# Norm sums: squares and convolution groups added on VectorE ahead of fewer ones-matmuls

## The diff under test

In the output projections `sumsq` is replaced by `sumsq_dve`: ScalarE squares the first slice into a float32 accumulator, VectorE adds the squares of the following ones, the last add writes bf16, and one ones-matmul of a tile stands where eight stood. The sums at the kernel's start keep `sumsq`. In the convolution VectorE adds values and squares of the groups pairwise and then by fours, and two ones-matmuls stand behind every fourth group instead of behind each. The row buffers of the layer norm move to another place.

```diff
+    A = tmp("acc", 4096, 512)
...
+    def sumsq_dve(t, d, w):
+        q = t % 2
+        b = 6 + q
+        ACB = SQ[3]
+        X = XT[q][d]
+        if d == 0:
+            s.op("act", lambda h: h.activation(out=A.v[:, 0:w], in_=X.v[:, 0:w], func=AF.Square), reads=[X.key], writes=[A.key])
+            return lambda: None
+        S = SQ[d % 3]
+        s.op("act", lambda h: h.activation(out=S.v[:, 0:w], in_=X.v[:, 0:w], func=AF.Square), reads=[X.key], writes=[S.key])
+        if d < 7:
+            s.op("dve", lambda h: h.tensor_tensor(out=A.v[:, 0:w], in0=A.v[:, 0:w], in1=S.v[:, 0:w], op=ALU.add), reads=[S.key, A.key], writes=[A.key])
+            return lambda: None
+        s.op("dve", lambda h: h.tensor_tensor(out=ACB.v[:, 0:w], in0=A.v[:, 0:w], in1=S.v[:, 0:w], op=ALU.add), reads=[S.key, A.key], writes=[ACB.key])
+        return lambda: s.op("pe", lambda h: h.matmul(bank(b)[:, 0:w], lhsT=onesb, rhs=ACB.v[:, 0:w], start=True, stop=True),
+                            reads=["onesb", ACB.key], writes=bk(b))
...
-                st = sumsq(t, d, w)
+                st = sumsq_dve(t, d, w)
...
-        SQC = [Buf("sqc%d" % i, NRM_o + i * 135, YPH, True) for i in range(6)]
-        LM = [Buf("lm%d" % i, NRM_o + 810 + i * YPH, YPH) for i in range(2)]
+        SQC = [Buf("sqc%d" % i, NRM_o + i * 135, YPH, True) for i in range(8)]
+        PY = [tmp("py%d" % i, 4312 + i * 135, YPH, True) for i in range(3)] + [Buf("py3", NRM_o + 1080, YPH, True)]
+        LM = [xsb("lm%d" % i, 2160 + i * YPH, YPH) for i in range(2)]
...
-                q = SQC[nsc[0] % 6]
-                nsc[0] += 1
+                q = SQC[g]
                 s.op("dve", lambda h, y=y, q=q: h.tensor_tensor(out=q.v, in0=y, in1=y, op=ALU.mult), reads=["yp.%d.%d" % (c, g)], writes=[q.key])
-
-                def st(c=c, g=g, y=y, q=q):
-                    def f2(h):
-                        h.matmul(bank(6)[:, 0:YPH], lhsT=bones, rhs=y, start=(c == 0 and g == 0), stop=(c == 15 and g == 7))
-                        return h.matmul(bank(7)[:, 0:YPH], lhsT=bones, rhs=q.v, start=(c == 0 and g == 0), stop=(c == 15 and g == 7))
-                    s.op("pe", f2, reads=["cst", "yp.%d.%d" % (c, g), q.key], writes=bk(6, 7))
-                defer(3, st)
+                if g % 2 == 1:
+                    y0 = YS[:, c, (g - 1) * YPH:g * YPH]
+                    q0 = SQC[g - 1]
+                    P = PY[g // 2]
+                    s.op("dve", lambda h, y=y, y0=y0, P=P: h.tensor_tensor(out=P.v, in0=y0, in1=y, op=ALU.add), reads=["yp.%d.%d" % (c, g - 1), "yp.%d.%d" % (c, g)], writes=[P.key])
+                    s.op("dve", lambda h, q=q, q0=q0: h.tensor_tensor(out=q0.v, in0=q0.v, in1=q.v, op=ALU.add), reads=[q.key, q0.key], writes=[q0.key])
+                if g % 4 == 3:
+                    P0, P1 = PY[g // 2 - 1], PY[g // 2]
+                    q0, q1 = SQC[g - 3], SQC[g - 1]
+                    s.op("dve", lambda h, P0=P0, P1=P1: h.tensor_tensor(out=P0.v, in0=P0.v, in1=P1.v, op=ALU.add), reads=[P0.key, P1.key], writes=[P0.key])
+                    s.op("dve", lambda h, q0=q0, q1=q1: h.tensor_tensor(out=q0.v, in0=q0.v, in1=q1.v, op=ALU.add), reads=[q0.key, q1.key], writes=[q0.key])
+
+                    def st(c=c, g=g, P0=P0, q0=q0):
+                        def f2(h):
+                            h.matmul(bank(6)[:, 0:YPH], lhsT=bones, rhs=P0.v, start=(c == 0 and g == 3), stop=(c == 15 and g == 7))
+                            return h.matmul(bank(7)[:, 0:YPH], lhsT=bones, rhs=q0.v, start=(c == 0 and g == 3), stop=(c == 15 and g == 7))
+                        s.op("pe", f2, reads=["cst", P0.key, q0.key], writes=bk(6, 7))
+                    defer(3, st)
```

More of the change, by code:

```diff
@@ L920, in build_more @@
                     build(*build_q.pop(0))
-        nsc = [0]
         def conv(c):
```

## The computation

```python
def rms_norm(x, g):
    y = xf * lax.rsqrt(jnp.mean(xf * xf, axis=-1, keepdims=True) + EPS)
    return (y * g)
...
for i in range(DEPTH):
    shift, scale, gate = ada_modulation(c, w_ada[i], b_ada[i])
    h = rms_norm(x, g_norm[i]) * (1.0 + scale) + shift
    ...
    elif kind == 2:
        a, ag, z = jnp.split(jnp.einsum('bsd,de->bse', h, w_in_c), 3, axis=-1)
        glu = a * jax.nn.sigmoid(ag)
        ext, conv_c_new = with_history(glu, hist_c, CCONV_W - 1)
        y = causal_depthwise_conv(ext, w_conv_c) + b_conv_c
        y = jax.nn.silu(layer_norm(y, ln_c_g, ln_c_b))
        out = jnp.einsum('bse,ed->bsd', y * jax.nn.silu(z), w_out_c)
    ...
    x = x + gate * out
return rms_norm(x, g_final), ...
```

## Baseline

| | |
|---|---|
| three runs | 2365.78, 2369.69, 2367.87 us |
| profiled execution | 2366.21 us |
| its span (slowest of 8 cores) | 2364.4 us |
| TensorE busy | 2123.2 us (90%) |
| VectorE busy | 1304.7 us (55%) |
| ScalarE busy | 715.5 us (30%) |
| chain that ended last | TensorE 73%, VectorE 10%, DMA 6% |
| ones-matmuls of the RMS norms (L521) | 200, busy 72.6 us |

### Its profile

One profiled execution on the slowest core, in us unless ns is written; L12 is line 12 of the kernel. 1 busy time (PEld: TensorE's weight loads), 2 busy tenths in 40 slices (PEclk: granted clock), 3 DMA queues, 4 the chain that ended last, 5 costly groups with the idle time before them and its releaser, 6 DMA issues.

```text
span 2364.4 us, 38679 instructions; the slowest of 8 cores (2350.3 to 2364.4 us)
## 1 busy us (share of the span) xinstructions
PE 2123.2 (90%) x12651; PEld 1168.9 (49%) x12651; DVE 1304.7 (55%) x2565; ACT 715.5 (30%) x1237; POOL 197.6 (8%) x373
## 2 busy tenths in 40 slices
PE   1296799999989999999999899999788999999997
PEld 0042355555545555555554465556344544555553
DVE  1366566323466666666445454544674457776545
ACT  1631133333331111111243232223454443332121
POOL 2000210110011111110001100000000010000000
PEclk9598899999999999999999999999899999999999
DMA  9500362663452333332356644543466372022334
GB/s 188 137 14 5 47 101 33 127 105 84 141 108 46 57 57 56 58 57 43 109 161 136 122 83 92 112 84 81 121 147 185 123 159 38 2 46 46 90 97 140
DMA packets 145091, 215.04 MB, mean 91 GB/s; under 512 B 16800, under 2 KB 85408, under 8 KB 144160
## 3 DMA queue, kind: packets, MB, share of 16 engines
q0 software_dynamic: 50544, 96.00, 25.7%
q1 hardware_dynamic: 94352, 116.56, 16.1%
HBM read 255.07 MB, written 53.43 MB: 130 GB/s over the span
## 4 chain that ended last, share of the span: by engine, by line
PE 73%; DVE 10%; DMA 6%; issue 5%; ACT 4%; POOL 1%; DVEq 0%; ACTq 0%; SPq 0%; POOLq 0%
PE ps L468 50%; PE ps L611 16%; PE ps L935 3%; DVE big L527 2%; DVE big L733 2%; PE ps L521 2%; DMA big<-ybuf 2%; DMA big<-w_ada 2%; DVE big L531 1%; DMA ybuf<-big 1%; ACT big L534 1%; ACT big L729 1%; DMA big<-xt 1%; PE ps L949 1%; DVE big L1034 1%
## 5 line engine op out<-in xcount | busy, mean ns | idle before, releaser
L468 PE MATMUL ps<-big 128*128 128x384 bf16 (+4 forms) x7360 | 1362.7, 345 | 65.3 <-ACT big L1060 31.0
L468 PEld LDWEIGHTS ps<-big 128*128 128x128 bf16 x7360 | 715.5, 98 | 653.8 <-issue 91.1
L611 PE MATMUL ps<-big 128*128 128x384 bf16 (+4 forms) x2560 | 483.9, 343 | 0.7 <-ACT big L1060 0.7
L611 PEld LDWEIGHTS ps<-big 128*128 128x128 bf16 x2560 | 250.7, 98 | 206.4 <-issue 5.3
L635 DVE SCALAR_TENSOR_TENSOR big<-ps,big 128x384 f32<-128x384 f32 (+3 forms) x192 | 111.0, 581 | 217.1 <-PE ps L611 213.4
L520 ACT ACTIVATE big<-big 128x384 bf16<-128x384 f32 (+4 forms) x200 | 106.5, 552 | 315.1 <-DVE big L635 269.1
L534 ACT ACTIVATE big<-big 128x384 bf16<-128x384 f32 (+3 forms) x160 | 117.8, 736 | 111.3 <-DVE big L531 102.6
L975 DVE TENSOR_TENSOR big<-big,ps 128x384 bf16<-128x384 f32 (+1 forms) x96 | 50.3, 524 | 167.4 <-ACT big L971 155.7
L521 PE MATMUL ps<-big 128*128 128x384 bf16 (+4 forms) x200 | 72.6, 379 | 74.8 <-ACT big L520 74.5
L726 PE MATMUL ps<-big 128*128 128x512 bf16 (+1 forms) x576 | 128.3, 385 | 6.5 <-DVE big L692 2.5
L873 ACT ACTIVATE big<-ps 128x384 bf16<-128x384 f32 (+3 forms) x80 | 42.0, 525 | 283.0 <-PE ps L468 283.0
(11 more groups left out here) (112 smaller groups left out, 1563.5 us busy)
## 6 DMA issues: line engine op xcount, KB each, us to landing
big<-w_ada POOLq DMA_DIRECT2D x96, 256.0 KB, 5.9
big<-w_in_b POOLq DMA_DIRECT2D x64, 256.0 KB, 6.0
big<-w_in_c POOLq DMA_DIRECT2D x48, 256.0 KB, 5.5
big<-xbuf SPq DMA_DIRECT2D x56, 192.0 KB, 4.8
xbuf<-big SPq DMA_DIRECT2D x48, 192.0 KB, 3.2
gbuf<-big SPq DMA_DIRECT2D x16, 548.0 KB, 5.8
big<-gbuf SPq DMA_DIRECT2D x16, 548.0 KB, 4.8
ybuf<-big SPq DMA_DIRECT2D x16, 540.0 KB, 3.1
```

Of the source, the lines that this page charges most:

```text
L468: ins = h.matmul(out, lhsT=lhs(k), rhs=rhs(k), start=(k == 0), stop=(k == n - 1))
L611: ins = h.matmul(bank(b)[:, 0:w], lhsT=w8[e // 8][:, e % 8, :], rhs=YS[:, e, x0:x0 + w], start=(i == 0), stop=(i == 15))
```

## Measured

Slower: a run takes 1.7% more time than it did.

The changed kernel took 2407.72 us (median of 4 runs, 2403.56 to 2410.98), a ratio of 1.0168 to the kernel before, 95% interval 1.0145 to 1.019: about 40 us slower. The profiled execution took 2410.98 us, its slowest core 2409.1 us.

What follows compares the result with a forecast made beforehand. TensorE was taken to set the time in both changed places. The output projections' -13 us and the convolution's +35 us summed to +22 us, giving 2390 us, range 2358 to 2410 us.

Steps and rivals of the forecast that it cites:

- The first wait of a block: Convolution: TensorE waits about 3.3 us at a block's first sum matmul while VectorE finishes squares, weight builds and adds.
- A second wait of 1.4 us a block: Convolution: the second sum comes three projections after the first and waits some 1.4 us more.
- the convolution's +35 us: Convolution: waits outweigh the 1.4 us saved by +2.3 us a block, about +35 us in sixteen blocks.
- 13 us kept of 27 in the output projections: Output projections: 140 removed ones-matmuls free about 27 us; VectorE's backlog gives back about 14 us, leaving -13 us.
- The strongest rival: VectorE has idle room, sum matmuls find operands ready, nearly all 50 us are kept: about 2328 us; chance of faster 0.15.
- the 50 us: TensorE time freed by removed ones-matmuls: about 27 us in the output projections and about 23 us in the convolution.

## Review

### Why the prediction was right, and where its terms were wrong

**The main cause.** The forecast was 2390 us, 22 us slower; the changed kernel took 2407.72 us, about 40 us slower (ratio 1.0168). It is slower because in fourteen of the sixteen channel blocks of the convolution TensorE stands 3.0 us ahead of a sum matmul whose operands VectorE has not yet added, and in thirteen of them then runs at half its clock for some microseconds. In the convolution blocks (326 us before, 363 us after) the removed matmuls were worth 21.8 us; idle time rose by 32 us, from 17.8 to 49.8; the granted clock fell from 1.00 to 0.91, which made the same matmuls 26.7 us longer. That sums to 37 us. With the sums placed eight work items behind their groups instead of three (in all blocks but one), every operation kept, the stretch took 300 us at a clock of 0.99 and the kernel was 0.92% faster than before. With the convolution part of the change alone the ratio was 1.0158.

Of the 18 us between forecast and measurement, 13 are a saving in the output projections that did not come, and 2 are the convolution (+37 instead of +35); the rest lies within the interval of the measurement.

**The first wait of a block: right, its size in part by luck.** The forecast said that VectorE, working in order, is still in its list of squares, weight builds and adds when TensorE reaches the first sum, and worked the wait out as 3.3 us; the trace has 3.01 us, block after block. Two parts of that sum were off and offset each other: in the block read instruction by instruction VectorE's first square starts 2.55 us after the block's first tap matmul and not 1.2, since the products of the projections stand ahead of it on VectorE, and its list takes 5.0 us and not 6. The Trainium skill (PSUM — Partial Sum Buffer, Engine vs sequencer instructions) says that VectorE's and ScalarE's queues are strict FIFO and that matmuls start in program order. The trace agrees: the taps of the eighth group, which needed nothing more from VectorE, stood behind the waiting sum for those 3.01 us.

**A second wait of 1.4 us a block: wrong.** I had priced an add at 0.3 us by its record, but back to back these small operations start 0.21 us apart, so the last adds of a block's two halves lie 4.9 us apart where I had counted 6. TensorE came to the second sum, three projections later, 6.9 us behind the first (5.4 us in the block that kept its full clock), and found its operands ready in fourteen of the sixteen blocks; in the two that no projections follow it waited 0.54 and 1.97 us. I had counted 58 us of added waiting in all, and 32 us came.

**The clock was missing from the sum.** Its 26.7 us stood in for the waits that did not come, so the convolution's +35 us met the measured +37 us partly by luck. That idle TensorE caused it was tried directly: 25 matmuls without use put into each first wait brought the clock back to 0.99, and the blocks became 22 us shorter although TensorE had 45 us more to do. The Trainium skill (TensorE: Matmul & The Clock Gate, HAM oscillation — how this bites in real kernels) describes the same pattern for a wait on DMA, one that returns with each tile and lets the clock fall each time, "Every single K-tile". The trace here agrees in thirteen of fourteen blocks, with 0.50 granted for three to seven microseconds behind the wait; in the other block the clock stayed at 1.00.

**13 us kept of 27 in the output projections: mis-sized; they kept none.** With this part of the change alone the ratio was 1.0001 (0.9976 to 1.0026). I had priced a slice's gate operation, square and add at 1.7 us on VectorE, 2.9 us with everything else against 2.8 us on TensorE, and called the backlog small. It was not: at the end of the last projection a slice took VectorE 2.28 us, of which it stood 0.80 us for ScalarE's square, and the last sum came 8.85 us after TensorE was done. The projections became 21.5 us shorter, and the layers behind them and the tail took it back. The 27 us were too little as well: before, the ones-matmuls there had waited 21.0 us for ScalarE's squares, which the forecast left out. This step is also the one that could have been mended: with each add moved two slices back, behind the next gate operations, a slice took VectorE 1.38 us instead of 2.28, the projections became 50.4 us shorter, and the kernel with this part alone was 1.7% faster than before (ratio 0.983).

**The strongest rival**, idle room on VectorE that would keep nearly all of the 50 us, was priced at 2328 us, which counts only 40 of them. It did not happen with the sums and adds where the change put them: VectorE has the room (59% busy), but not at the moment when TensorE asks. How much both moved placements gain together was not tried.

### What to carry to other kernels

Work moved off the busiest engine is worth its time only if the receiving engine has it done when the busy one comes by: work out, from the durations in program order, when the operand is ready and when the consumer arrives, and place the consumer behind that point before judging the trade. An engine that works in order must not be given an operation right behind the one that starts another engine on its operand; put an item or two of other work between. And a wait of TensorE is priced with what the granted clock does behind it.

### What the runs showed of the hardware that I had not expected

- Frequent waits of up to 0.9 us left the granted clock at 1.00 in the convolution blocks; one wait of 3.0 us in most blocks brought it to 0.91, with stretches at 0.50 behind thirteen of fourteen such waits. In the block shown the clock was still 1.00 in the idle time and fell as the matmuls began again; in others it fell within the wait (0.72 in the last microsecond ahead of the sum at 1401.97 us).
- Adding 400 matmuls made the convolution blocks 22 us shorter.
- The records of 270-column adds on VectorE last 0.29 us, but back to back they start 0.21 us apart, so mean durations overstate a row of such small operations. None of these adds uses the result of the operation right before it; what that would do was not tried.
